# Moving the product that sums y's squares behind the fourth memory branch product, and rounding y ahead of its root

**Profile.** One profiled execution on the slowest core, in us unless ns is written; L12 is line 12 of the kernel. 1 busy time (PEld: TensorE's weight loads), 2 busy tenths in 40 slices (PEclk: granted clock), 3 DMA queues, 4 the chain that ended last, 5 costly groups with the idle time before them and its releaser, 6 DMA issues.

```text
span 814.0 us, 14233 instructions
## 1 busy us (share of the span) xinstructions
PE 751.5 (92%) x5888; PEld 605.6 (74%) x5888; DVE 511.2 (63%) x894; ACT 322.5 (40%) x653; POOL 28.5 (4%) x54
## 2 busy tenths in 40 slices
PE   5999999999999998999998979999989999867976
PEld 4999999999777885668875979999955555433432
DVE  5862889984688548998869797577552333303322
ACT  4454446544466343654664655344321110100000
POOL 0000000000100100001000000000000000000000
PEclk9999999999999999999999999999989999989899
DMA  9445454665635548889899695855969999999995
GB/s 369 167 161 209 155 199 165 221 228 194 211 106 213 193 184 304 337 302 326 318 367 385 224 348 191 317 197 192 403 265 396 420 421 421 420 420 422 420 421 218
DMA packets 33845, 232.58 MB, mean 286 GB/s; under 512 B 3920, under 2 KB 4200, under 8 KB 7136
## 3 DMA queue, kind: packets, MB, share of 16 engines
q1 hardware_dynamic: 27936, 199.56, 63.2%
q0 software_dynamic: 5840, 32.05, 10.7%
HBM read 216.72 MB, written 15.37 MB: 285 GB/s over the span
## 4 chain that ended last, share of the span: by engine, by line
PE 64%; DMA 16%; DVE 10%; SPq 5%; ACT 4%; issue 2%; POOL 0%; DVEq 0%; ACTq 0%; POOLq 0%
PE bank L563 16%; PE bank L960 12%; PE bank L551 12%; DMA M<-in_w_exp_gate 7%; SPq L1405 5%; PE bank L1134 4%; DMA M<-in_w_exp_down 3%; PE bank L620 3%; DMA M<-in_mem_v 2%; DMA out_p_ssm<-M 1%; DVE at_r L235 1%; PE bank L1180 1%; PE bank L1112 1%; ACT M L1721 1%; PE bank L1189 1%
## 5 line engine op out<-in xcount | busy, mean ns | idle before, releaser
L235 DVE TENSOR_TENSOR at_r<-W,at_r 128x1024 fp32r<-128x1024 f32 x100 | 121.1, 1222 | 68.3 <-ACT at_r L1550 44.5
L551 PE MATMUL bank<-HN,W 128*128 128x264 f32 x640 | 150.6, 389 | 0.0
L563 PE MATMUL bank<-at_r,at_r 128*128 128x264 f32 (+1 forms) x1152 | 142.4, 286 | 0.9 <-ACT M L1526 0.9
L563 PEld LDWEIGHTS bank<-at_r,at_r 128*128 128x128 f32 x1152 | 141.2, 190 | 1.4 <-DVE at_r L235 1.2
L551 PEld LDWEIGHTS bank<-HN,W 128*128 128x128 f32 x640 | 119.9, 190 | 24.1 <-issue 3.8
L960 PE MATMUL bank<-at_r,at_r 128*128 128x264 f32 x960 | 121.1, 288 | 1.5 <-DVE M L2355 0.8
L960 PEld LDWEIGHTS bank<-at_r,at_r 128*128 128x128 f32 x960 | 119.2, 191 | 2.3 <-issue 1.0
L1526 ACT ACTIVATE M<-bank 128x264 f32<-128x264 f32 (+4 forms) x110 | 43.7, 407 | 147.9 <-PE bank L551 70.7
L1134 PE MATMUL bank<-M,W 128*32 128x256 f32 x1024 | 66.8, 417 | 18.3 <-DMA M<-in_w_exp_up 14.6
L1550 ACT ACTIVATE at_r<-W 128x1024 fp32r<-128x1024 f32 x60 | 62.5, 1054 | 16.2 <-PE bank L563 12.3
L1134 PEld LDWEIGHTS bank<-M,W 128*32 128x32 f32 x1024 | 33.7, 119 | 46.5 <-DMA M<-in_w_exp_up 15.7
(11 more groups left out here) (367 smaller groups left out, 925.4 us busy)
## 6 DMA issues: line engine op xcount, KB each, us to landing
W<-in_w_in SPq DMA_DIRECT2D x42, 1024.0 KB, 5.0
M<-in_w_exp_gate SPq DMA_DIRECT2D x32, 1024.0 KB, 23.8
M<-in_w_exp_up SPq DMA_DIRECT2D x32, 1024.0 KB, 24.4
M<-in_w_exp_down SPq DMA_DIRECT2D x32, 1024.0 KB, 26.2
W<-in_w_mem_kv SPq DMA_DIRECT2D x8, 1024.0 KB, 7.1
M<-in_mem_kT SPq DMA_DIRECT2D x8, 1024.0 KB, 6.0
M<-in_state_ssm POOLq DMA_DIRECT2D x8, 1024.0 KB, 7.6
out_s_ssm<-M POOLq DMA_DIRECT2D x8, 1024.0 KB, 7.3
```

The source lines that it names most:

```text
L235: return eng.tensor_tensor(low, x, high.bitcast(F32), ALU.subtract)
L551: mm = pe.matmul(bank[:, 0:n], w[:, k, P * c:P * (c + 1)], x[:, k, 0:n], start=(k == 0), stop=(k == KT - 1))
L563: mm = pe.matmul(bank[:, 0:n], w[:, k, :], x_[:, k, 0:n], start=(k + i == 0), stop=(k == KT - 1 and i == 2))
```

**Timings so far.**

- median of three runs: 818.21 us (816.57 to 819.12)
- the profiled execution: 815.86 us, span 814.0 us
- PE busy: 751.5 us (92%)
- DVE busy: 511.2 us (63%)
- ACT busy: 322.5 us (40%)
- DMA rate in the last ten of 40 slices: 396 420 421 421 420 420 422 420 421 218 GB/s (with the slice before: 265, 396)
- chain that ended last: PE 64%; DMA 16%; DVE 10%; SPq 5%; ACT 4%

**Reference program.**

```python
return rms_norm(y * jax.nn.silu(z), lw['ssm_norm_g']), h_new
...
merged = (gt[:, :, 0] * jnp.einsum('ble,ed->bld', y_ssm, lw['w_br_ssm'])
          + gt[:, :, 1] * jnp.einsum('ble,ed->bld', y_swa, lw['w_br_swa'])
          + gt[:, :, 2] * jnp.einsum('ble,ed->bld', y_mem, lw['w_br_mem']))
x1 = x + jnp.einsum('bld,de->ble', merged, lw['w_out'])
```

**Change tried.** The wait for y's squares and the product with ones move on TensorE from ahead of the `memb` tiles to behind the fourth of them. VectorE writes its seven slices into `RS`, the place that the root goes to, because `TQ` is scratch of the `memb` merges. On ScalarE the two copies that round y now come first, with a wait for all eight counts of `y_ready` (they overwrite the squares), and the root comes behind the rounding of weight half 15.

```diff
             for m in range(8):
                 full(branch_half(next_proj(("swa", m)), m, Q_SPLIT, True, True), ("swa", m))
                 last_use[("swa", m // 2)] = ("swa", m)
-            pe.wait_ge(sem("y_ready"), 8)
-            squares("ss_y", 3, TQ.unsqueeze(1), 0, 1, T)
             pe.wait_ge(sem("input_split"), 3)
             for m in range(8):
                 full(branch_half(next_proj(("memb", m)), 8 + m, MQ_SPLIT, True, True), ("memb", m))
                 last_use[("memb", m // 2)] = ("memb", m)
+                if m == 3:
+                    pe.wait_ge(sem("y_ready"), 8)
+                    squares("ss_y", 3, RS.unsqueeze(1), 0, 1, T)
...
-            rstd("ss_y", RS, D_INNER, T, True)
-            act.wait_ge(sem("y_ready"), 1)
+            act.wait_ge(sem("y_ready"), 8)
             for half in range(2):
                 k = slice(KT * half, KT * (half + 1))
                 a.activation(Y_SPLIT[0][:, k, :], C[:, k, :], ACT.Copy).then_inc(sem("input_rounded"), 1)
...
             for h in range(14, 34):
                 branch_rounded(h)
+                if h == 15:
+                    rstd("ss_y", RS, D_INNER, T, True)
...
-                    v.tensor_reduce(TQ[:, tokens], Z[:, :, tokens].rearrange("p j t -> p t j"), AX.X, ALU.add
+                    v.tensor_reduce(RS[:, tokens], Z[:, :, tokens].rearrange("p j t -> p t j"), AX.X, ALU.add
                                     ).then_inc(sem("y_ready"), 1)
```

**Forecast.** TensorE was taken to bound the kernel where the change acts: 4.5 us of wait removed, VectorE's merges only about 3.9 us earlier, net about 4.2 us, nearly all reaching the end. 818.2 - 4.2 = 814.0 us, range 811.5 to 816.8.

**Effect.** Faster: a run takes 0.6% less time than it did.

The kernel after takes 812.38 us in the median of ten runs (808.74 to 815.28), the kernel before 817.33 us in ten runs beside them (813.99 to 819.32). The ratio is 0.994 with a 95% interval of 0.9918 to 0.9963, which is 3.0 to 6.7 us less.

The account below looks back on a forecast made before the run.

Parts of the forecast that it names:

- The wait goes and its product comes back free of waits behind the fourth memory tile: TensorE ahead of the memory tiles: the 4.50 us wait goes, the 0.85 us product returns behind the fourth, about 493.3 us.
- VectorE's merges move 3.9 us earlier and free the sixth memory tile's bank 0.3 us late: VectorE among memory tiles: merges about 3.9 us earlier; the third, at some 497 us, frees the bank about 0.3 us late.
- the forecast's tiles of 2.98 us: TensorE's branch products: 576 matmuls in 71.50 us without a gap, about 2.98 us for a tile of 24.
- Rounding y early keeps VectorE's low parts in step: ScalarE: rounding y starts at about 486 instead of 488.99 us, so it keeps VectorE's low parts in step.
- The price of the wait was its 4.50 us: TensorE ahead of the product with ones: removing the 4.50 us wait for VectorE's last slice gives 4.5 us less.
- Nearly all of it reaches the end: Behind the branches, through the experts: nearly all of the net 4.2 us gain was expected at the kernel's end.
- The strongest way to no gain: Expert loads: the stream, already full before the routing, sets the end; time stays at 818 us; within 0.3% 0.18.
- The other way: Memory tiles: bank and weight waits give the 4.5 us back; time stays at 818 us; within 0.3% 0.18.

**Why the prediction was right, and where it was not.**

**The main cause: TensorE no longer waits for the sum of y's squares.** In the kernel before it stood still for 4.50 us between the window tiles and the memory tiles, for VectorE's last slice of squares; in the kernel after, the 288 matmuls of eight window and four memory tiles and then the product with ones follow each other without a gap. Three runs show that the wait is the cost, and not the order. With the order of the kernel before, but half of the squares left out and the slices done early, so that the wait was gone, the stretch from the first window tile to the first output tile took 95.89 us, against 101.76 us before and 96.13 us with the change, and the time was 808.31 us beside 818.14 us. With the same half left out but the slices in their old places, a wait of 4.24 us stayed, the stretch took 101.52 us and the time did not move beyond its interval (815.07 us beside 817.36 us), so VectorE's smaller work is not what gained. With the new order on ScalarE alone a wait of 3.64 us stayed, and the time did not move beyond its interval either (816.04 us beside 817.36 us, ratio 0.9964 to 1.0009).

**The forecast held:** 814.0 us with a range of 811.5 to 816.8, measured 812.38 us; a gain of 4.2 us, measured 4.95 us with an interval of 3.0 to 6.7. The mechanism is the one that was forecast, but that the number came so close is in part luck. In the two profiles, lined up at the first window tile, the gain at the end is 7.1 - 3.0 = 4.1 us. It is made of 5.6 us in the stretch, more than forecast, and of 1.5 us lost behind it, where next to nothing was forecast.

- *The wait goes and its product comes back free of waits behind the fourth memory tile: right.* The product with ones took 0.61 us there, with no idle time ahead of it. Put behind the first memory tile instead, it met a wait of 0.89 us, with about the same time in the end (811.47 us beside 817.36 us before).
- *VectorE's merges move 3.9 us earlier and free the sixth memory tile's bank 0.3 us late: both were measured, but the second does not follow from the first.* Counted from the end of the last slice, the first merge of a memory tile came 483.63 - 482.24 = 1.39 us behind it instead of 491.21 - 485.88 = 5.33 us, 3.94 us earlier, and TensorE's weight load waited 0.28 us for the bank. The bank is freed by the third merge, though. Moved from 500.12 us by the forecast's 3.9 us it would have ended at 496.7 us, ahead of the 497.2 us at which the forecast's tiles of 2.98 us want the bank; the forecast put it at 497 us without a reason. In the run the third merge came 3.4 us earlier by the same count (10.81 us behind the last slice instead of 14.24 us), and TensorE wanted the bank 38.9 us after the first window tile's start, not 39.8 us as forecast. That 0.28 us came so close to 0.3 us is in part luck.
- *Rounding y early keeps VectorE's low parts in step: right, and the change needs it.* With the product moved and the root left ahead of the rounding, TensorE waited 9.10 us ahead of the fifth memory tile and the kernel took 819.33 us, more than before. In ScalarE's program y's rounding then stood behind the root, and the root waited 10.84 us for the moved product.
- *The price of the wait was its 4.50 us: too small.* The sum treated the wait as idle time alone. In the profile before, the 4 us right behind it ran at a mean granted clock of 0.57, with 19 matmuls instead of 35; the kernel after held 1.00. In the run with ScalarE's new order alone, where the clock stayed at 1.00 behind a wait of 3.64 us, the same 576 matmuls took 70.44 us, against 71.98 us. So the clock adds about 1.5 us, by an estimate from single executions, and 4.5 + 1.5 - 0.3 for the bank makes 5.7 us; the stretch shows 5.63 us. The Trainium skill, Perfetto Trace Analysis, section Matmul Optimizations, says that the matmul engine scales its power with its utilization, so that matmuls should run back to back; the 0.57 behind the wait and the 1.00 without it agree, and the 1.00 behind 3.64 us shows that not every wait cost clock here.
- *Nearly all of it reaches the end: right up to the experts' loads, with something lost behind them.* The chain that ended last goes over to SyncE's issues of expert loads at 661.27 us instead of 669.95 us; less the 3.0 us from ahead of the window tiles that is 5.65 us, the whole gain of the stretch. The last expert load landed 5.1 us earlier by the same count. Most of the loss is in one row behind it: its 16 matmuls took 3.42 us in the kernel after, at a mean granted clock of 0.55, and 1.93 us at 1.00 in the kernel before. In the kernel before the fall came one load sooner, at a mean clock of 0.50 to 0.64, and stretched 32 matmuls from 1.93 to 3.33 us; that cost nothing on the chain, as TensorE waited for the last load behind them. Neither kernel owns this: of the five other profiles two, with the product alone moved and with the half squares early, look like the kernel before at this place (1.93 us), and three like the kernel after (2.96 to 3.62 us), among them two kernels with the product in its old place.
- *The strongest way to no gain, an expert stream that sets the end whatever TensorE does, did not come about.* SyncE's wait for the routing result stayed at 7.0 us, and the issues of the expert loads moved with TensorE, as just said. The other way, that waits for banks and weights among the memory tiles give the gain back, came to 0.28 us.

The Trainium skill, Perfetto Trace Analysis, section Optimization Strategy, advises to find the gaps on the limiting engine and what ends each. Here that gap was one row of the timeline: its 4.50 us stand against the 5.63 us that the stretch gained.

**What to carry to other kernels.**

When the engine that sets the time waits for a small result that nobody needs soon, move the product behind work that is ready, and then go along the program of every engine that takes the result: whatever stands there behind its consumer and is needed soon (here y's rounding behind the root) must be put ahead, or the wait comes back larger elsewhere, 9.10 us instead of 4.50 here. Look at what the limiting engine's clock does right behind a wait, as it can be part of the wait's price (here 1.5 us on 4.50). Before making the late producer cheaper, look at what else holds it: with half of the squares left out the wait here stayed at 4.24 us, because the last slice stood behind the low part of a weight chunk that came late.

**What the runs showed that was not expected.**

TensorE's granted clock behind a wait. Ahead of the memory tiles or among them it was 0.57 over the 4 us behind 4.50 us idle, 0.63 behind 4.24 us, and 0.50 from 500 to 504 us behind 9.10 us; behind 3.64 us and behind 0.89 us it stayed at 1.00. The length of the wait does not tell it by itself: near the end, ahead of the same 32 matmuls on expert weights, a wait of 2.90 us in the kernel before was followed by 0.50, and one of 2.94 us in the kernel after by 1.00. These are single executions, as is each profile.

The kernel with the product alone moved took 5.1 us longer up to the first output tile in its profile, but its median rose by 2.0 us only (0.4 to 5.1 by the interval). Its profiled execution, 816.00 us, was one of the fastest of its ten. In that profile the stretch from the first output tile to the first expert product was 46.60 us against 48.05 us before, and from there to the end 205.77 us against 206.84 us. Part of a delay is thus taken back behind the branches, and part of a gain may be lost there; what decides this stays open.

The first window tile began between 454.3 and 458.5 us in the seven profiles, with the same program ahead of it. A difference of a few microseconds between two spans is read only after both have been lined up at the last point that the change cannot touch.
